# All transposes on TensorE, x scaled by VectorE, first weights in order of need, in a Hymba-style layer on eight cores

### What does this kernel compute?

```python
hc = modulate(rmsnorm(ctx, norm_mix), csh_a, csc_a)         # 256 context tokens
hx = modulate(rmsnorm(x, norm_mix), sh_a, sc_a)             # 2048 latent tokens
# shifts, scales and gates come from silu(c) @ w_ada, D = 1024
q_m, k_m, v_m, o_m, gates, q_a, k_a, v_a = project_tokens(h, w_in, ...)   # short conv + silu on q_m, k_m
hm = mlstm_bidirectional(q_m, k_m, v_m, gates, state_of_context)          # 4 heads x 128, chunkwise, two directions
y_m = mlstm_merge(hm, o_m, gain)
y_a = window_attention(rope(q_a) / 8, rope(k_a), v_a, k_ctx, v_ctx, sink) # 8 q heads, 2 kv heads x 64, |i-j| <= 128
x = x + g_a * (concat([y_m, y_a]) @ w_out)
x = x + g_f * conv_glu(modulate(rmsnorm(x, norm_ffn), sh_f, sc_f), w_up, conv, w_down)   # 2816 wide
return rmsnorm(x, final_norm)
```

### What does the change do?

The 66 DMA transposes become transposes on TensorE against an identity: the keys in five groups of up to four tiles (krt), queries (qrt), attention output (yt) and mLSTM output (ymt) four blocks of 128x128 at a time. ScalarE copies the first three from PSUM to SBUF, VectorE the fourth. The keys get eight buffers in place of two. The scaling of x (xn) moves from ScalarE to VectorE. GpSimd issues the attention's q weights after 6 scaled tiles of x, the first four blocks of wq after 8 and the w_ada columns of the later gates (adst) after 12. All order strings are new; SyncE's holds loads and stores alone.

```diff
+KRG = [[2, 3, 4, 5], [6, 7, 8, 9], [0, 1], [10, 11, 12, 13], [14, 15, 16, 17]]
 PE_PLAN = (
-    "a0t0t1a2k0k1t0t1k0k1c2c0q0t1t2t3t4q0q1k2k0k1q2k3t0t1q2q1k0q2k3q4c1c5c6t1t7t1t7c5c1q7q2q0k1k3s4q1s6t3s4t2s6t3t2s4k3q2q0k1"
...
-    "c2v1s4s6K0o3C4C6c0o2K3v1C4o2o1v0K2o3o1s4s6K2v3p4s6r1r2s4s6s4s6C4p6s4s4s6s4s6C4S0b1S2b3p6s4s4h6S0p4f4B4b0f6B4b0h6f4S0h6S1"
...
+    "a0t0t1a2k0k1t2t3c0c1k2k3c0c1j0t0t1t2t3c0c1t2t3k4c0k3k5k1c2k6k0c3c4c2c5q1q3t0t1t2t4Q6j3q7Q0j1q2s6c0c1Q2Q3s4q2q0s4s6t2t1t3"
...
+    "c1s4Y0s6o3r2s4C6Y3r0K3p4s6v3s6s4o1s6Y3s4s6s4C6p4s6o0s4Y1s6v2s4K0s6o3C4o0p4s6K0v1s4s6Y0s4s6C4b1b2S3p6s4S1s4s6Y0s4s6p4s6s6"
+    "s4Y0s6s4p6s4s4s6Y0s4s6p4s6s6s4Y0s6s4p6s4s4f6Y0p4h6S0B4Y1b2f4h6S0B4b1f4m0B6b1O0h4f6S1O0h4m2S3B6b1O2f6O0h4S1m2B6O0b1f6O2h4"
...
 SP_PLAN = (
-    "xxxxrxxkxkrkxxkxrxxqxrqkkxxqxqkkxxqkkqlqkqkqqkqqkqqkkqkqpkppppppppppppppp1yy1y1y1y1y11yy11y1yy1y1y11y1yy1FZZZZZZZZZZZZZZ"
-    "ZZ"
+    "xxxxrxxxrxxxrxxxrxxxxxl1111111111111111FZZZZZZZZZZZZZZZZ"
 )
...
             elif kind == "slot":
-                w.wait_ge(d_krb[krb_no[kblk] % 2], 16 * (krb_no[kblk] // 2 + 1))
-                w.wait_ge(d_qrb[T % 2], 16 * (T // 2 + 1))
+                w.wait_ge(a_kc, KR_OF[kblk] + 1)
+                w.wait_ge(a_qc, T + 1)
...
+            elif kind == "krt":
+                b = single((kind, i), a_kc, n)
...
+                for s, ti in enumerate(KRG[i]):
+                    ins = e.transpose(psb(b)[:, s * 128:(s + 1) * 128], krb[kr_buf(ti)][:], identb[:])
+                ins.then_inc(p_krt, 1)
+            elif kind == "qrt":
+                b = single((kind, i), a_qc, n)
+                w.wait_ge(g_qrope, n)
+                for s in range(4):
+                    ins = e.transpose(psb(b)[:, s * 128:(s + 1) * 128], qrb[(n - 1) % 2][:, s * 128:(s + 1) * 128], identb[:])
+                ins.then_inc(p_qrt, 1)
...
(scalar)
-            elif stage == "xn":
-                n = NO["x"][i]
-                w.wait_ge(g_pow, n)
-                e.activation(xnb[(n - 1) % 8][:], xbuf[(n - 1) % 3][:], AF.Copy, scale=stat[:, 1, i:i + 1]).then_inc(a_xn, 1)
+            elif stage == "kc":
+                tis = KRG[i]
+                w.wait_ge(p_krt, i + 1)
+                e.copy(kaT[:, tis[0] * 128:(tis[-1] + 1) * 128], psb(bank_of[("krt", i)])[:, 0:len(tis) * 128]).then_inc(a_kc, 1)
+            elif stage == "qc":
+                w.wait_ge(p_qrt, i + 1)
+                e.copy(ya[i][:].rearrange("p g t -> p (g t)"), psb(bank_of[("qrt", i)])[:, 0:512]).then_inc(a_qc, 1)
...
(vector)
+            elif stage == "xn":
+                n = NO["x"][i]
+                w.wait_ge(a_sq, n)
+                w.wait_ge(g_pow, n)
+                e.tensor_scalar(xnb[(n - 1) % 8][:], xbuf[(n - 1) % 3][:], stat[:, 1, i:i + 1], None, ALU.mult).then_inc(v_xn, 1)
...
+            elif stage == "ymc":
+                n = NO["ymt"][i]
...
+                w.wait_ge(p_ymt, n)
+                e.tensor_copy(ymT[(n - 1) % 3][:].rearrange("p k t -> p (k t)"), psb(bank_of[("ymt", i)])[:, 0:512]).then_inc(v_ymc, 1)
...
(gpsimd)
-        for j in range(4, 6):
-            e.dma_start(out=wq[j][:], in_=wqk_d[j]).then_inc(wq_in(j)[0], 16)
-        e.dma_start(out=wqa[:], in_=wqa_d.rearrange("k p n -> p k n")).then_inc(d_wqa, 16)
-        for j in range(6, 8):
+        for j in range(4, 8):
             e.dma_start(out=wq[j][:], in_=wqk_d[j]).then_inc(wq_in(j)[0], 16)
...
+            elif stage == "l_wqa":
+                w.wait_ge(v_xn, 6)
+                e.dma_start(out=wqa[:], in_=wqa_d.rearrange("k p n -> p k n")).then_inc(d_wqa, 16)
             elif stage == "l_wq":
                 w.wait_ge(p_ada, 2)
+                w.wait_ge(v_xn, 8)
...
             elif stage == "l_ada":
+                w.wait_ge(v_xn, 12)
...
(sync)
-            elif stage == "kr":
...
-                e.dma_start_transpose(out=kaT[:, i * 128:(i + 1) * 128].unsqueeze(1), in_=krb[(n - 1) % 2][:]).then_inc(d_krb[(n - 1) % 2], 16)
-            elif stage == "qr":
...
-                e.dma_start_transpose(out=ya[i][:], in_=qrb[(n - 1) % 2][:]).then_inc(d_qrb[(n - 1) % 2], 16)
-            elif stage == "yat":
...
-                e.dma_start_transpose(out=ya[i][:], in_=yat[(n - 1) % 2][:]).then_inc(d_yat[(n - 1) % 2], 16)
...
-            elif stage == "ym":
...
-                e.dma_start_transpose(out=ymT[(n - 1) % 3][:], in_=ytm[:]).then_inc(d_ymT[(n - 1) % 3], 16)
```

More of the change, by code:

```diff
@@ L79 @@
 CH = [(1, 1), (0, 1)] + [(ti, 0) for ti in range(NTT - 1)]
+KRG = [[2, 3, 4, 5], [6, 7, 8, 9], [0, 1], [10, 11, 12, 13], [14, 15, 16, 17]]
+KR_OF = {ti: gi for gi, tis in enumerate(KRG) for ti in tis}
 QUARTERS = [(q, qu) for q in (2, 4, 3, 5) for qu in range(4)]
@@ L100 @@
 XS = list(range(2, 10)) + [0, 1] + list(range(10, NTT))
+SWEEP = range(NT - 1, -1, -1)
 NO = {k: numbered(v) for k, v in dict(
@@ L114 @@
     pv=range(NT),
+    krt=range(len(KRG)),
+    qrt=range(NT),
+    yt=range(NT),
+    ymt=list(SWEEP),
     kt=range(len(CH)),
@@ L150 @@
                                               r="spr", R="spr2", b="bkt", S="S", f="hf", h="hb", B="bst", O="out", T="tr2", d="down").items()}
-PE_STAGES.update({"u": ("upa", of("up")), "w": ("upv", of("up")), "g": ("gates", [1])})
+PE_STAGES.update({"j": ("krt", of("krt")), "Q": ("qrt", of("qrt")), "Y": ("yt", of("yt")), "m": ("ymt", of("ymt")), "u": ("upa", of("up")), "w": ("upv", of("up")), "g": ("gates", [1])})
 ACT_STAGES = {
-    "x": ("sq", of("x")), "X": ("xn", of("x")), "t": ("mod", of("tr", lambda i: i[1] == 0)), "k": ("va", of("kvg")), "c": ("acc", of("conv")),
+    "K": ("kc", of("krt")), "q": ("qc", of("qrt")), "p": ("yc", of("yt")),
+    "x": ("sq", of("x")), "t": ("mod", of("tr", lambda i: i[1] == 0)), "k": ("va", of("kvg")), "c": ("acc", of("conv")),
     "C": ("th", of("conv")), "g": ("gates", of("gates")), "v": ("v", of("v", lambda i: i % 2)), "o": ("rt", of("o")), "s": ("exp", of("slot")),
@@ L158 @@
 DVE_STAGES = {
+    "X": ("xn", of("x")),
+    "M": ("ymc", of("ymt")),
     "a": ("ada", of("ada")), "A": ("adar", of("adar")), "t": ("mod", of("tr", lambda i: i[1] != 0)), "k": ("kr", of("kvg")), "q": ("qr", of("qa")),
@@ L169 @@
     "y": ("og", of("hb")), "H": ("hp", of("hb")), "n": ("np", of("n")), "d": ("wdb", range(NCG)), "z": ("fp", of("fin")), "Z": ("fx", of("fin", by_act)),
-    "A": ("l_ada", of("adar")), "C": ("l_wq", [0]), "v": ("l_wv", [0]), "o": ("l_wo", [0]), "O": ("l_wout", [0, 1]), "u": ("l_up", range(NCG)),
+    "A": ("l_ada", of("adar")), "a": ("l_wqa", [0]), "C": ("l_wq", [0]), "v": ("l_wv", [0]), "o": ("l_wo", [0]), "O": ("l_wout", [0, 1]), "u": ("l_up", range(NCG)),
     "l": ("l_wdn", range(NCG))}
 SP_STAGES = {
-    "x": ("x", of("x")), "r": ("rope", range(4)), "l": ("late", [0]), "k": ("kr", of("kvg")), "q": ("qr", of("qa")), "p": ("yat", of("pv")),
@@ L174 @@
-    "1": ("x1", of("n")), "y": ("ym", of("hb")), "F": ("fn", [0]), "Z": ("out", of("fin"))}
+    "x": ("x", of("x")), "r": ("rope", range(4)), "l": ("late", [0]),
+    "1": ("x1", of("n")), "F": ("fn", [0]), "Z": ("out", of("fin"))}
 PE_PLAN = (
-    "a0t0t1a2k0k1t0t1k0k1c2c0q0t1t2t3t4q0q1k2k0k1q2k3t0t1q2q1k0q2k3q4c1c5c6t1t7t1t7c5c1q7q2q0k1k3s4q1s6t3s4t2s6t3t2s4k3q2q0k1"
-    "q3q1c2k0k3c0k1k3c2c0c1g3p4s6v2s6v0s4s6c1K0K2c3p4s6c0c1s4s6c2v0s4s6c1C4c0C4K2K3p6v2s4c1c0s4s6v2s4c1s6C4A0K2A3C4p6K1c2s4c1"
@@ L185 @@
[L185 to L188, removed]
@@ new lines @@
+    "s6v1s4s6v0s4K1s6K3v0C4v1C4K0K3v1C6v0C4K1K2A3A0C6v1K0v2v0C4o1K0c2C6o0K1A3v2c0C4A1K2o3c1C6c0A2C4K3v1A0K2C6o3c0o1c2C4A0K1v3"
+    "o0C6A1c2o0A1c3Y0v1K0A2p4s6Y0c1s4s6A0o2s4s6c0A2C4Y2p6s4o2s6s4A2K2s6s4v2C4p6s4A2s4s6c2s4s6Y3p4s6o1s4s6c3s4Y0v2s4K1p4s6o0s6"
+    "c1s4Y0s6o3r2s4C6Y3r0K3p4s6v3s6s4o1s6Y3s4s6s4C6p4s6o0s4Y1s6v2s4K0s6o3C4o0p4s6K0v1s4s6Y0s4s6C4b1b2S3p6s4S1s4s6Y0s4s6p4s6s6"
+    "s4Y0s6s4p6s4s4s6Y0s4s6p4s6s6s4Y0s6s4p6s4s4f6Y0p4h6S0B4Y1b2f4h6S0B4b1f4m0B6b1O0h4f6S1O0h4m2S3B6b1O2f6O0h4S1m2B6O0b1f6O2h4"
@@ new lines @@
+    "S0m1B6b0O1O0f4m1B6T2b0T3O1h4f6S2O1m3h4S0B6b2O0f6O1h4S2m0O0B6T1b2T3f4O0m1B6u3b0f4O1h6O2m1S3h4B6b3S1O0f6O1T0T2w3h4u1S0w2m3"
+    "u0B6O1b3f6O3h4w0m1S2B6b3O1T0T2f6O1m0u2u3h4B6O0S1f4O2m1w0B4O1T0T2h6O1f4w0m2h6u3O1O0w2m0u1T0T3O2w0O1m2u3u1O0T2T3w4O1w0u1u0"
+    "w2w1u0T3T2w1R3R4u0u1w2w0u2u1w0w2u0u1w2w0u2u1w0w2u0u1w2w0u2u1w0w2u0u1w2w0u2u1w0d2d0d1d0d1d0w1d0d1d0d1d0d1d0d1u0d1w2d1d0d1"
+    "d0d1u0d1w2d1u0d1w2u1d0w2u0d1w2u1d0w2u0d1w2u1d0w2u0d1w2u1d0w2u0d1w2u1d0w2u0u1w2w0u2u1w0w2u0u1w2w0u2u1w0w2u0u1w2w0u2u1w0w2"
@@ L192 @@
+    "u0u1w2w0u2u1w0w2u0u1w2d0d2d0d1d0d1w0d1d0d1d0d1d0d1d0u1d0w2d0d1d0d1d0u1d0w2d0u1d0w2u0d1w2u1d0w2u0d1w2u1d0w2u0d1w2u1d0w2u0"
+    "d1w2u1d0w2u0d1w2u1u0w2w1u2u0w1w2u1u0w2w1u2u0w1w2u1u0w2w1u2u0w1w2d1d0d1d0d1d0d1u0d1w2d1d0d2d0d1u0d1w2d1d0d2u0d1w2u1d0w2d0"
+    "u1d0w2u0d1w2u1d0w2d0u1d0w2u0d1w2u1d0w2u0d1w2d1u0d1w2u1d0w2u0d1w2u1u0w2w1u2u0w1w2d1u0d1w2d1d0d1u0d2w1u2d0w1u0d2w1d2d0d2u0"
+    "d1w2u1d0w2u0d1w2d1d0d1u0d2w1u2d0w1u0d2w1d2d0d2d0d1d0d1d0d2d1d0d2"
 )
 ACT_PLAN = (
```

(121 more changed lines are left out.)

37 lines of the change are left out of this document (2 added, 35 removed).

### Where does the old version spend its time?

One profiled execution on the slowest core, in us unless ns is written; L12 is line 12 of the kernel. 1 busy time (PEld: TensorE's weight loads), 2 busy tenths in 40 slices (PEclk: granted clock), 3 DMA queues, 4 the chain that ended last, 5 costly groups with the idle time before them and its releaser, 6 DMA issues.

```text
span 941.5 us, 17656 instructions; the slowest of 8 cores (924.9 to 941.5 us)
## 1 busy us (share of the span) xinstructions
PE 822.3 (87%) x5658; PEld 449.1 (48%) x5658; DVE 594.6 (63%) x1180; ACT 469.9 (50%) x826; POOL 365.1 (39%) x450
## 2 busy tenths in 40 slices
PE   0164998989999955887999999999999999999996
PEld 0133545555554434554555554555545554455552
DVE  0032496878766777888866565556655566566676
ACT  0453664777867545898876420333302342223563
POOL 4132384658534547878640070033000150001334
PEclk9997898999999985999999999999999999999998
DMA  9999536469680154333467310162201431000223
GB/s 134 206 201 166 149 81 85 52 75 106 84 99 13 31 104 94 98 82 87 110 117 127 63 27 1 24 112 32 36 1 23 79 56 24 1 1 12 90 113 157
DMA packets 67850, 74.24 MB, mean 79 GB/s; under 512 B 32176, under 2 KB 51632, under 8 KB 67760
## 3 DMA queue, kind: packets, MB, share of 16 engines
q0 software_dynamic: 29696, 37.79, 28.3%
q1 hardware_dynamic: 38064, 35.32, 15.2%
HBM read 95.60 MB, written 8.39 MB: 110 GB/s over the span
## 4 chain that ended last, share of the span: by engine, by line
PE 74%; DMA 10%; DVE 5%; issue 4%; ACT 4%; POOL 2%; SPq 1%; POOLq 0%; DVEq 0%; ACTq 0%
PE pp L538 51%; PE pp L735 16%; DMA xbuf<-x 3%; PE pp L616 2%; PE pp L629 2%; DMA wada<-w_ada 2%; DMA ropet<-rope 1%; DMA xbuf<-ctx 1%; DMA adst<-w_ada 1%; ACT pT L849 1%; DMA kaT<-krb 1%; DVE sTm L1164 1%; PE pp L558 1%; DVE wout L1111 1%; DVE x L1203 1%
## 5 line engine op out<-in xcount | busy, mean ns | idle before, releaser
L538 PE MATMUL pp<-hxT,wub 128*128 128x410 bf16 (+3 forms) x1760 | 318.0, 337 | 3.0 <-ACT hxT L942 1.1
L538 PEld LDWEIGHTS pp<-hxT,wub 128*128 128x128 bf16 x1760 | 169.9, 98 | 144.1 <-issue 12.2
L962 ACT ACTIVATE fac<-pp,ffcw 128x410 f32<-128x410 f32 (+1 forms) x110 | 75.6, 688 | 161.1 <-PE pp L538 159.7
L1230 DVE SCALAR_TENSOR_TENSOR fac<-pp,ffcw,fac 128x410 f32<-128x410 f32 (+2 forms) x110 | 70.7, 643 | 108.3 <-ACT fac L962 108.1
L969 ACT ACTIVATE fac<-fac 128x410 f32<-128x410 f32 (+1 forms) x110 | 59.5, 543 | 111.7 <-DVE fac L1241 111.4
L1261 DVE TENSOR_TENSOR x<-pp,x 128x512 f32<-128x512 f32 x128 | 87.5, 687 | 37.9 <-PE pp L735 37.5
L735 PE MATMUL pp<-wdb,qT 128*128 128x512 bf16 x384 | 103.8, 379 | 0.0
L1374 POOL DMA_DIRECT2D wub<-w_up x22 | 12.3, 563 | 200.4 <-PE pp L538 193.5
L735 PE MATMUL pp<-wdb,kT 128*128 128x512 bf16 x320 | 89.9, 379 | 0.0
L849 ACT ACTIVATE pT<-pp 128x1024 bf16<-128x1024 f32 x78 | 77.2, 1025 | 19.6 <-PE pp L616 19.3
L1241 DVE SCALAR_TENSOR_TENSOR fac<-pp,ffcw,fac 128x410 f32<-128x410 f32 (+1 forms) x110 | 70.0, 637 | 1.4
(11 more groups left out here) (190 smaller groups left out, 1403.0 us busy)
## 6 DMA issues: line engine op xcount, KB each, us to landing
wub<-w_up POOLq DMA_DIRECT2D x22, 512.0 KB, 5.2
adst<-w_ada POOLq DMA_DIRECT2D x16, 512.0 KB, 8.5
xbuf<-x SPq DMA_DIRECT2D x16, 512.0 KB, 10.1
x<-x SPq DMA_DIRECT2D x16, 512.0 KB, 3.7
out<-x SPq DMA_DIRECT2D x16, 512.0 KB, 2.6
wdb<-w_down POOLq DMA_DIRECT2D x22, 256.0 KB, 6.5
...
```

Source lines behind the costliest of these rows:

```text
L538: ins = e.matmul(ps1(b)[:, c0_:c0_ + n], lhs(k), rhs(k), start=(k == 0), stop=(k == KC - 1))
L962: e.activation(fac[f][:, 0:o1 - o0], ps1(bank_of[("upa", i)])[:, o0 - i0:o1 - i0], AF.Identity, bias=ffcw[:, c, 3:4], scale=ffcw[:, c, 1:2 ...
L1230: e.scalar_tensor_tensor(ac[:, s:m], ps1(bank_of[("upa", i)])[:, o0 - i0 - 1 + s:o1 - i0 - 1], ffcw[:, c, 0:1], ac[:, s:m], ALU.mult, ALU. ...
```

### How fast was the old version?

| | before |
|---|---|
| median of 3 runs | 939.81 us (939.55 to 940.55) |
| the profiled execution's own time | 943.05 us |
| its span on the slowest core (core 3) | 941.5 us |
| TensorE (PE) busy | 822.3 us, 87% |
| VectorE (DVE) busy | 594.6 us, 63% |
| ScalarE (ACT) busy | 469.9 us, 50% |
| GpSimd (POOL) busy | 365.1 us, 39% |
| mean granted TensorE clock of core 3 | 0.964 |

### What did the forecast say?

TensorE was taken to set the pace from 100 to 325 us and to be as full behind 425 us. Sum: 939.8 - 21 (start) - 8 (second stretch) + 14.3 (transposes) = 925 us, range 908 to 942 us.

### Faster or slower?

New time over old: 1.0219, so slower.

| | before | after |
|---|---|---|
| median of 4 runs | 939.68 us (937.28 to 940.55) | 960.00 us (957.66 to 961.91) |
| the profiled execution's own time | 943.05 us | 960.02 us |
| its span on the slowest core | 941.5 us (core 3) | 958.2 us (core 0) |
| TensorE busy | 822.3 us | 843.4 us |
| VectorE busy | 594.6 us | 612.2 us |

The ratio of after to before is 1.0219, 95% interval 1.0190 to 1.0249: the kernel became slower by 20.3 us.

What follows compares the result with a forecast made beforehand.

Steps and rivals of the forecast that it cites:

- the slow side: Whole kernel: little early gain, packed softmax and stalls from new evacuations give 948 us; chance of slower 0.14.
- the second stretch: 325 to 375 us, where TensorE idles 21.0 us: net 8 us back, with more softmax left to the end.
- The gains named against it: Second stretch: scaling of w_out moves forward under the attention; the 4.6 us ymT transfer becomes a short transpose and copy.
- The start: 21 to 100 us, where TensorE idles 41.7 us on a late feed of x: half given back, 21 us.
- the 4 MB of w_ada: Early loads: 4 MB of w_ada, held back with q weights and four wq blocks until x has advanced.
- The transposes: TensorE, in stretches it bounds: 210 transposes at 1.09 us for 16, costing 14.3 us.
- The copies out of PSUM: ScalarE and VectorE: 37 evacuations added by the transposes, with no time of their own in the sum.
- 20.6 us of scaling: Scaling of x: ScalarE loses 20.6 us, taken over by VectorE, busy early only 19.7 of 79 us.
- the packed softmax: End of the attention, slow case: softmax packed there costs as much as the w_out scaling saves.
- an early gain of about 6 us: First stretch, slow case: the start gives back only about 6 us.
- new waits in order: TensorE, slow case: the new evacuations stall it in order; no size of its own given.

### Why was the prediction wrong?

A time of 925 us was forecast; the kernel takes 960.0 us instead of 939.7 us, past the 948 us given for the slow side. The sum was 21 us back at the start, 8 us back between 325 and 375 us, and 14.3 us for transposes.

**The main cause: the new order pauses the attention and leaves it to the end, without cover.** No exponential of the attention runs from 200 to 250 us, where there were 19, and 27 of 78 instead of 14 come behind 321 us, when TensorE has no other large work left. There each step waits for the one before: score product, exponential, product with the values. ScalarE stands 12.8 us waiting for TensorE and TensorE 11.0 us for ScalarE, and a tile takes 8.0 us. The attention's last division starts at 371.2 us instead of 350.6 us, 20.6 us later; 6.5 us of that come back before the first addition of the output projection to x, and 2.6 us are added behind it, which makes the 16.7 us by which the two profiled executions differ (20.3 us between the medians). The test is the order alone: with the change otherwise untouched and the orders of four engines between 189 and 372 us made anew, so that the attention is spread over the pause, the last division starts at 347.6 us, and the time falls from 1.0219 to 1.0129 of before, 950.55 us: some 9 us of the 20 come back. The rest was located but not tested apart, as told below.

**The step that failed is the second stretch, forecast at 8 us back.** It was seen that more of the softmax is left to the end, and ScalarE's exponentials were held to bound it there; at that price, 13 more at 1.02 us would be 13.3 us. But ScalarE was not the bound; it was busy 33.5 of 48.3 us (321.00 to 369.30 us). The price is the chain of two engines that wait for each other, at a lowered clock: a score product takes 511 ns there, 412 ns in the old end. The gains named against it are real: all of w_out is scaled by 354.3 us, inside that tail, and the copy by DMA of the mLSTM output is gone. Behind the tail the first addition to x now follows the last division after 15.4 us instead of 21.9 us. That is 6.5 us won against 20.6 us: 14.1 us lost where 8 us were to be won.

**The start, forecast at 21 us back, gave 6.3 us, and these were spent before they reached the end.** The queue of SyncE was cleared of transposes, but loads of x still set the start: the last of them is issued at 103.5 us instead of 116.3 us, yet ScalarE stands 52.0 us ahead of the squares (48.6 us before), 46.7 us of it for x, and the median load of a token tile takes 9.7 us from issue to landing (10.8 us before). Of the 4 MB of w_ada that were to be held back, only two blocks of 512 KB were loaded early before (issued at 10.6 us, now at 92.1 us), and the DMA engines move 181 GB/s in the first 100 us, where they moved 177. TensorE waits 21.0 us for w_ada as before, and 19.7 us for x instead of 27.0 us. It was 6.3 us busier in the first 100 us; from 100 to 321.6 us it stands 17.9 us (221.6 less 203.67) where it stood 11.6 us. Both kernels have TensorE busy for 247.4 us when the last o product is done, at 321.6 us in both, and the kernel after has 13 exponentials fewer behind it.

**The transposes were priced as 14.3 us to be added to the end, and pure TensorE time is not what they cost.** Sixteen groups of four queries take 6.0 us, 0.38 us each; one alone shows 0.219 us, so each further one adds (0.375 - 0.219) / 3 = 0.05 us, and 210 about 11 us. The Trainium skill, "TensorE: Matmul & The Clock Gate", section "Wait — 56ns, not 53.3ns?", gives 55.6 ns from start to start at 128 columns and the full clock; the 0.05 us of these rows agree. Doing every transpose twice took 959.09 us, no more than 960.0 us: in this order they fit into idle time, as far as can be told. What they do cost depends on the order. With the transposes alone put into the old order the kernel took 971.01 us, 33 us more than before: the sweep's additions to x ran 132.5 us instead of 115.1 us. Which waits did that is open. The copies out of PSUM that come with the transposes, counted as 37 and given no time, are 53: 37 on ScalarE, 21.4 us in all, and 16 on VectorE, 6.7 us. So ScalarE, which was to lose 20.6 us of scaling, ended 6.5 us busier (476.4 us for 469.9).

**What the kernel with the attention spread did not give back** is about 12 us by the ratio, 8.1 us between the profiled executions. Of these, 6.3 us lie ahead of the first addition to x, which starts at 378.8 us (372.5 us). With more attention ahead of them, the last o product is evaluated at 331.7 us instead of 321.0 us and the last v product starts at 336.5 us (321.6 us before); half of w_out is loaded into the buffer of the v weights and so starts later (338.7 us, 324.1 us before), and TensorE stands 17.2 us while VectorE waits for w_out and scales it. Moving the eight scalings of w_out between other work of VectorE took 12 us off that wait and left the time at 1.0122 of before, for they then ended at 376.0 us instead of 362.2 us. So the two orders trade: o and v products held for cover delay w_out, done early they leave the attention bare. That this is all of the remainder was not shown: doing each transpose twice in the kernel with the attention spread took 3.8 us more (the intervals overlap), so the transposes may have a share. A w_out in a buffer of its own would tell; it wasn't tried.

**The slow side was thought of and sized too small.** It named the packed softmax, an early gain of about 6 us and new waits in order, and let the packed softmax cost only what the earlier scaling of w_out saves. TensorE's early gain was about that; the packed softmax cost 20.6 us against 6.5 us.
